# Gate and up products of a SwiGLU layer: one stationary tile for three token chunks in turn

## The chip, the cores and the metric

The kernel runs on one core of a Trainium2 chip. The metric is device time in microseconds (us) of one launch. Engines are named as in the profile: PE is TensorE (matmul), PEld its weight loads, DVE is VectorE, ACT is ScalarE, POOL is GpSimd, and SP issues the transfers.

## The reference, cut to what matters

One encoder layer runs on 512 prompt tokens and 1024 sample tokens with shared weights, everything in float32. The change lies in the feed-forward part alone, which works on all 1536 tokens at once:

```python
    h2 = rmsnorm(x, g_ffn) * (1 + scale2) + shift2
    ff = (jax.nn.silu(h2 @ w_gate) * (h2 @ w_up)) @ w_down     # D_MODEL = 1024, D_FF = 2816
    return x + gate2 * ff
```

## The kernel before, in words

The feed-forward part is the last stage (`second_half`). The normalized input h2 lies transposed in SBUF, 8 blocks of 128 channels by 1536 tokens, split into two parts that add up to the float32 value: `h_hi` and `h_lo`. Weights are split in the same way (`wff_hi`, `wff_lo`). A product of two split operands is three matmuls, hi by hi, hi by lo and lo by hi, all accumulated in one PSUM bank; the helper `mm3` (L95 to L99) issues them, so its lines L97, L98 and L99 stand for all such products in the profile. In a gate or up product the stationary operand of L97 and of L98 is the same weight block (`wff_hi`) and that of L99 is `wff_lo`; in a down product the stationary operand is `ff_hi` for L97 and L98.

The hidden width of 2816 is 22 blocks of 128. They are done two at a time in 11 pairs (`pair(j)`, L1745, on TensorE). A pair has six weight tiles, `TILES` (L1325): G0 (gate, first block), U0 (up, first block), G1, U1, and the two down tiles D0 and D1. The first four are done one after the other. For each of them the kernel before goes over the three chunks of 512 tokens (`for c`, L1750), and for each chunk over the 8 channel blocks (`for k`), three matmuls each: 24 matmuls in a chunk, 72 in a tile. Chunk c of a gate tile accumulates in bank c, chunk c of an up tile in bank 3 + c. When a chunk is complete, its last matmul raises `g_summed` or `u_summed`.

What follows a chunk: ACT takes the silu of a gate chunk into `scratch` (L1445). DVE multiplies an up chunk with it (L1568, `ff_raw`), ACT makes its high part (L1458, `ff_hi`), and DVE the low part (L1570, `ff_lo`, raises `ff_ready`). Both take the chunks in order, product and split of one before the product of the next.

Then come the down products: 24 groups n (12 token tiles by two halves of the 1024 output columns), six matmuls each, over both blocks of the pair. Group n writes bank (6 + n) mod 8. Before groups 0, 8 and 16 TensorE waits until the chunk that holds their tokens is ready for the second block of the pair (`ff_ready`, L1769); from group 2 it waits for all silus of the pair (L1775), from group 5 for all products (L1773), and from group 8 until DVE has gated group n - 8 (L1771). DVE gates each group (L1581), and POOL (L1683) or DVE (L1587) adds it to the residual. Before the gates of a pair DVE also splits the first weight tile of the next pair (`split_lo`, L1432), for which ACT makes the high part (L1428) once the transfer has landed; the transfer is issued when U1 is complete, since it takes the slot of that tile (`used`, L1378).

At the start of a gate or up tile TensorE waits for the tile's weights (`w_ready`), and at each chunk for its bank: for the gates of the last pair's down groups (L1756) in G0 and U0, for the silu of G0 in G1, and for the product of U0 in U1. In the first pair, chunks 0 and 1 of G0 are done earlier, between transposes (`gate_step`, L1721).

Of the kernel before, what the change touches and what calls it, by code (L numbers as in the profile page):

```python
# [24 lines left out]
KT = D // 128  # L25
T_PROMPT, T_SAMPLE = 512, 1024
T = T_PROMPT + T_SAMPLE
CH = 512
NCH = T // CH
# [65 lines left out]
def mm3(pe, out, lhs, rhs, start, stop):  # L95

    pe.matmul(out, lhs[0], rhs[0], start=start, stop=False)  # L97
    pe.matmul(out, lhs[0], rhs[1], start=False, stop=False)  # L98
    return pe.matmul(out, lhs[1], rhs[0], start=False, stop=stop)  # L99
# [1181 lines left out]
def second_half(nc, at, sem, banks, kept):  # L1281
# [10 lines left out]
    eps_t, h_hi, h_lo = kept.eps_t, kept.h_hi, kept.h_lo  # L1292
# [35 lines left out]
    g_summed, u_summed, silu_ready, product, ff_hi_s, ff_ready = (  # L1328
        sem("ff_" + n) for n in ("g_summed", "u_summed", "silu_ready", "product", "hi_s", "ready"))
# [25 lines left out]
    def waits_split(eng, n):  # L1355

        if on_pool(n):
            eng.wait_ge(split_pool, n // 2 + 1)
        else:
            eng.wait_ge(split_dve, n + 1 - min((n + 1) // 2, KT // 2))  # L1360

    with nc.Block() as block:
# [322 lines left out]
        @block.tensor  # L1685
        def _(pe):

            for t in range(TT):
                last = pe.matmul(banks[:, TB, 2 * t:2 * t + 2], sq_sum[:, 1, 128 * t:128 * t + 128],  # L1689
                                 ones_all[:, 0:2].bitcast(F32), start=True, stop=True)  # L1690
            last.then_inc(sq_summed, 1)

            def mix_out(m):
                n, t = divmod(m, TT)
                if t == 0 and n:
                    pe.wait_ge(wo_ready, n)
                if m >= NG:
                    pe.wait_ge(gated, m - NG + 1)
                elif m == 1:
                    pe.wait_ge(mix_rooted, 1)  # L1700
                for half in range(2):
                    for i in range(FT):
                        k, row = FT * half + i, FT * (1 - half) + i
                        last = mm3(pe, banks[:, m % NG, NO * half:NO * half + NO],
                                   (h_hi[:, k, 128 * t:128 * t + 128], h_lo[:, k, 128 * t:128 * t + 128]),
                                   (wo_hi[n % 2][:, row], wo_lo[n % 2][:, row]), i == 0, i == FT - 1)
                last.then_inc(o_summed, 1)

            def turn(n):
                c, k = divmod(n, KT)  # L1710
                pe.wait_ge(xn_dve, 3 * c + 3)
                pe.wait_ge(xn_act, c + 1)
                if n >= 2:
                    pe.wait_ge(t_ready, n - 1)
                elif n == 0:
                    pe.wait_ge(mix_rooted, 1)
                for i in range(4):
                    last = pe.transpose(banks[:, TB + n % 2, 128 * i:128 * i + 128], xn[:, i, 128 * k:128 * k + 128], ident[:])  # L1718
                last.then_inc(turned, 1)

            def gate_step(k, c):  # L1721

                if k == 0:
                    pe.wait_ge(w_ready, 1)
                    waits_split(pe, KT * c + KT - 2)
                    waits_split(pe, KT * c + KT - 1)
                    pe.wait_ge(gated, TT * OS)
                w = [part[:, 0].rearrange("p (k n) -> p k n", n=128) for part in (w_hi, w_lo)]
                last = mm3(pe, banks[:, c], (w[0][:, k], w[1][:, k]),
                           (h_hi[:, k, CH * c:CH * c + CH], h_lo[:, k, CH * c:CH * c + CH]), k == 0, k == KT - 1)  # L1730
                if k == KT - 1:
                    last.then_inc(g_summed, 1)
            for m in range(TT * OS - 4):
                mix_out(m)
            for i in range(4):
                mix_out(TT * OS - 4 + i)
                turn(2 * i)
                turn(2 * i + 1)
            for c in range(1, NCH):
                for k in range(KT):  # L1740
                    gate_step(k, c - 1)
                    turn(KT * c + k)
            waits_split(pe, KT * NCH - 1)

            def pair(j):  # L1745
                first = isinstance(j, int) and j == 0
                for i, (kind, f) in enumerate(TILES[:4]):
                    w = [part[:, i % 3].rearrange("p (k n) -> p k n", n=128) for part in (w_hi, w_lo)]
                    pe.wait_ge(w_ready, 6 * j + i + 1)
                    for c in range(2 if first and i == 0 else 0, NCH):  # L1750
                        if f == 0 and first:
                            if kind == UP:
                                pe.wait_ge(t_ready, NCH * KT)
                        elif f == 0:

                            pe.wait_ge(d_gated, DG * j - 5 + 3 * kind + c)  # L1756
                        elif kind == GATE:
                            pe.wait_ge(silu_ready, 6 * j + c + 1)
                        else:
                            pe.wait_ge(product, 6 * j + c + 1)  # L1760
                        for k in range(KT):
                            last = mm3(pe, banks[:, 3 * kind + c], (w[0][:, k], w[1][:, k]),
                                       (h_hi[:, k, CH * c:CH * c + CH], h_lo[:, k, CH * c:CH * c + CH]), k == 0, k == KT - 1)
                        last.then_inc((g_summed, u_summed)[kind], 1)
                pe.wait_ge(w_ready, 6 * j + 6)
                for n in range(DG):
                    t, half = divmod(n, 2)
                    if t % 4 == 0 and half == 0:
                        pe.wait_ge(ff_ready, 6 * j + 3 + t // 4 + 1)  # L1769
                    if n >= 8:  # L1770
                        pe.wait_ge(d_gated, DG * j + n - 7)  # L1771
                    elif n >= 5:
                        pe.wait_ge(product, 6 * j + 6)  # L1773
                    elif n >= 2:
                        pe.wait_ge(silu_ready, 6 * j + 6)  # L1775
                    elif first:
                        pe.wait_ge(squared, TT)
                    for f in range(2):
                        last = mm3(pe, banks[:, (6 + n) % 8],
                                   (ff_hi[:, f, 128 * t:128 * t + 128], ff_lo[:, f, 128 * t:128 * t + 128]),  # L1780
                                   [part[:, 1 + f, 512 * half:512 * half + 512] for part in (w_hi, w_lo)], f == 0, f == 1)
                    last.then_inc(d_summed, 1)
            pair(0)
            with pe.Fori(1, PAIRS) as j:
                pair(j)
# [73 lines left out]
```

## Time and profile before

| | us |
|---|---|
| three runs, median (lowest to highest) | 1932.93 (1932.72 to 1935.55) |
| profiled execution, span from first to last instruction | 1931.3 |
| what lies around the span, against the median | 1.6 |
| PE busy | 1848.6 (96%) |
| PEld busy | 1483.5 (77%) |
| DVE busy | 899.0 (47%) |
| ACT busy | 516.0 (27%) |
| POOL busy | 481.7 (25%) |

The profile is of one execution. Busy shares are averages over all stages; the feed-forward part takes the second half of the span, from 860 us on. A matmul's duration in the trace is longer than its distance to the next, since consecutive matmuls overlap in the pipeline, so the pace is read from start to start.

### The profile page before, as it was taken

How to read it: one execution, taken by the hardware profiler on the slowest of the kernel's cores; microseconds unless marked ns; L12 is line 12 of the kernel's file. 1: busy time of each engine (PE TensorE's matmuls, PEld its weight loads, DVE VectorE, ACT ScalarE, POOL GpSimd, SP SyncE). 2: the span in 40 equal slices, each digit the busy share in tenths (PEclk: the TensorE clock that was granted, in tenths of full speed). 3: DMA queues.
4: the chain of work that ended last, by engine and by line, in shares of the span. 5: the costliest groups of instructions: out<-in, count | busy, mean ns of one | idle time of the engine just before them, and what ended most of it. 6: DMA issues, size and time to landing. Idle time of an engine off the chain costs nothing.

```text
span 1931.3 us, 23585 instructions
## 1 busy us (share of the span) xinstructions
PE 1848.6 (96%) x8865; PEld 1483.5 (77%) x8865; DVE 899.0 (47%) x1378; ACT 516.0 (27%) x915; POOL 481.7 (25%) x415
## 2 busy tenths in 40 slices
PE   7699999979997799979999999999999999999999
PEld 2566888856666499968888888888888888888887
DVE  2743788157765824362525252525251515151515
ACT  3532333147763522451111111111111111101010
POOL 0300222034550413210404040404040404040404
PEclk9799999989997899989999999999999999999999
DMA  8264011051104051010111011111111101111113
GB/s 327 89 233 137 22 33 33 22 77 17 17 1 150 2 217 34 1 32 29 28 32 33 33 33 33 33 33 33 33 33 33 33 33 33 33 33 33 33 33 131
DMA packets 110370, 108.72 MB, mean 56 GB/s; under 512 B 19335, under 2 KB 87137, under 8 KB 110185
## 3 DMA queue, kind: packets, MB, share of 16 engines
q1 hardware_dynamic: 109353, 104.82, 17.9%
q0 software_dynamic: 960, 3.15, 0.4%
q8 instruction: 36, 0.59, 0.1%
q14 instruction: 21, 0.17, 0.0%
HBM read 98.50 MB, written 9.45 MB: 56 GB/s over the span
## 4 chain that ended last, share of the span: by engine, by line
PE 63%; DVE 2%; ACT 1%; issue 0%; ACTq 0%
PE banks L97 21%; PE banks L98 21%; PE banks L99 21%; DVE h_lo L1625 0%; DVE xn L1615 0%; DVE h_hi L1622 0%; PE banks L1689 0%; ACT t_second L1506 0%; ACT banks L1479 0%; PE banks L1718 0%; DVE mix_ring L1606 0%; DVE mix_ring L1603 0%; DVE wff_lo L1432 0%; ACT wff_hi L1428 0%; DVE ff_scratch L1581 0%
## 5 line engine op out<-in xcount | busy, mean ns | idle before, releaser
L1683 POOL TENSOR_TENSOR x<-x,ff_scratch 128x512 f32<-128x512 f32 x198 | 263.1, 1361 | 833.6 <-DVE ff_scratch L1581 833.0
L97 PE MATMUL banks<-h_hi,wff_hi 128*128 128x512 f32 x1056 | 413.8, 392 | 10.5 <-POOL h_lo L1670 5.7
L98 PE MATMUL banks<-h_lo,wff_hi 128*128 128x512 f32 x1056 | 412.0, 390 | 0.0
L99 PE MATMUL banks<-h_hi,wff_lo 128*128 128x512 f32 x1056 | 412.0, 390 | 0.0
L1432 DVE TENSOR_TENSOR wff_lo<-wff_raw,wff_hi 128x1024 fp32r<-128x1024 f32 x66 | 80.9, 1225 | 406.3 <-ACT wff_hi L1428 406.2
L97 PEld LDWEIGHTS banks<-h_hi,wff_hi 128*128 128x128 f32 x1056 | 198.9, 188 | 51.7 <-issue 8.8
L99 PEld LDWEIGHTS banks<-h_hi,wff_lo 128*128 128x128 f32 x1056 | 198.9, 188 | 41.5
L98 PEld LDWEIGHTS banks<-h_lo,wff_hi 128*128 128x128 f32 x1056 | 199.0, 188 | 40.4
L1581 DVE TENSOR_TENSOR ff_scratch<-banks,gate 128x512 f32<-128x512 f32 x264 | 177.2, 687 | 71.4 <-PE banks L99 47.0
L97 PE MATMUL banks<-wff_hi,ff_hi 128*128 128x512 f32 x528 | 205.4, 389 | 0.0
L98 PE MATMUL banks<-wff_lo,ff_hi 128*128 128x512 f32 x528 | 205.4, 389 | 0.0
L99 PE MATMUL banks<-wff_hi,ff_lo 128*128 128x512 f32 x528 | 205.4, 389 | 0.0
L1428 ACT ACTIVATE wff_hi<-wff_raw 128x1024 fp32r<-128x1024 f32 x66 | 70.0, 1060 | 438.8 <-DMA wff_raw<-in_w_up 354.1
L97 PE MATMUL banks<-h_hi,win_hi 128*128 128x512 f32 x384 | 151.3, 394 | 11.1 <-DVE win_lo L487 10.3
L98 PE MATMUL banks<-h_lo,win_hi 128*128 128x512 f32 x384 | 150.7, 393 | 0.0
L99 PE MATMUL banks<-h_hi,win_lo 128*128 128x512 f32 x384 | 150.6, 392 | 0.0
L817 POOL TENSOR_TENSOR m_ring<-mask,bias_pair 128x384 f32<-128x384 f32 (+1 forms) x96 | 90.2, 948 | 156.5 <-DMA mask<-in_masks 74.7
L99 PEld LDWEIGHTS banks<-wff_hi,ff_lo 128*128 128x128 f32 x528 | 99.1, 188 | 20.6
L97 PEld LDWEIGHTS banks<-wff_hi,ff_hi 128*128 128x128 f32 x528 | 99.1, 188 | 20.6
L98 PEld LDWEIGHTS banks<-wff_lo,ff_hi 128*128 128x128 f32 x528 | 99.1, 188 | 20.6
L97 PE MATMUL banks<-wo_hi,h_hi 128*128 128x256 f32 x384 | 110.1, 287 | 0.0
L98 PE MATMUL banks<-wo_lo,h_hi 128*128 128x256 f32 x384 | 109.7, 286 | 0.0
(174 smaller groups left out, 2505.4 us busy)
## 6 DMA issues: line engine op xcount, KB each, us to landing
ada_raw<-in_w_ada SPq DMA_DIRECT2D x16, 1024.0 KB, 7.1
wff_raw<-in_w_gate SPq DMA_DIRECT2D x22, 512.0 KB, 4.4
wff_raw<-in_w_up SPq DMA_DIRECT2D x22, 512.0 KB, 3.9
wff_raw<-in_w_down SPq DMA_DIRECT2D x22, 512.0 KB, 3.2
ada<-in_w_ada SPq DMA_DIRECT2D x4, 2048.0 KB, 12.8
win_raw<-in_w_in SPq DMA_DIRECT2D x16, 512.0 KB, 3.9
x_first<-in_x_sample SPq DMA_DIRECT2D x2, 2048.0 KB, 18.4
wo_raw<-in_w_o SPq DMA_DIRECT2D x4, 1024.0 KB, 9.2
```

Of the source, the lines that this page charges most:

```text
L97: pe.matmul(out, lhs[0], rhs[0], start=start, stop=False)
L98: pe.matmul(out, lhs[0], rhs[1], start=False, stop=False)
L99: return pe.matmul(out, lhs[1], rhs[0], start=False, stop=stop)
L817: pool.tensor_tensor(m_ring[:, u % 4, 0:n].rearrange("p (e x) -> p e x", e=rows), mask[:, k0:k0 + n].rearrange("p (e x) -> p e x", e=rows) ...
L1428: act.activation(w_hi[:, i % 3], w_raw[:, i % 3], ACT.Copy).then_inc(w_split_hi, 1)
L1432: dve.tensor_tensor(w_lo[:, i % 3], w_raw[:, i % 3], w_hi[:, i % 3].bitcast(F32), ALU.subtract).then_inc(w_ready, 1)
L1581: dve.tensor_tensor(scratch[:, n % 3], banks[:, (6 + n) % 8], gate2[:, REQ[t // 4], 512 * half:512 * half + 512], ALU.mult).then_inc(d_gat ...
L1683: pool.tensor_tensor(part, part, scratch[:, n % 3], ALU.add).then_inc(d_added, 1)
```

## The change

Inside a tile, the three chunks are no longer done one after the other. TensorE waits once, at the start of the tile, for what its last chunk waited for before. Then, for each channel block, it takes the high weight block against the high part of all three chunks, the same weight block against the low part of all three, and the low weight block against the high part of all three, each chunk into its own bank. The matmuls, their operands and the order of the sums in each bank are the same; the last matmuls of the three chunks are now the last three of the tile, and each raises the semaphore.

```diff
                     pe.wait_ge(w_ready, 6 * j + i + 1)
-                    for c in range(2 if first and i == 0 else 0, NCH):
+                    chunks = range(2 if first and i == 0 else 0, NCH)
+                    for c in chunks[-1:]:
                         if f == 0 and first:
                             if kind == UP:
                                 pe.wait_ge(t_ready, NCH * KT)
...
                             pe.wait_ge(silu_ready, 6 * j + c + 1)
                         else:
                             pe.wait_ge(product, 6 * j + c + 1)
-                        for k in range(KT):
-                            last = mm3(pe, banks[:, 3 * kind + c], (w[0][:, k], w[1][:, k]),
-                                       (h_hi[:, k, CH * c:CH * c + CH], h_lo[:, k, CH * c:CH * c + CH]), k == 0, k == KT - 1)
-                        last.then_inc((g_summed, u_summed)[kind], 1)
+                    for k in range(KT):
+                        for m, (part, h) in enumerate(((0, h_hi), (0, h_lo), (1, h_hi))):
+                            for c in chunks:
+                                last = pe.matmul(banks[:, 3 * kind + c], w[part][:, k], h[:, k, CH * c:CH * c + CH],
+                                                 start=k == 0 and m == 0, stop=k == KT - 1 and m == 2)
+                                if k == KT - 1 and m == 2:
+                                    last.then_inc((g_summed, u_summed)[kind], 1)
```

## Rows read from the trace of the kernel before

**Rows 1.** The page: the span, and busy time (share of the span) and instructions by engine.
```profile
span 1931.3 us, 23585 instructions
PE 1848.6 (96%) x8865; PEld 1483.5 (77%) x8865; DVE 899.0 (47%) x1378; ACT 516.0 (27%) x915; POOL 481.7 (25%) x415
```

**Rows 2.** Stretches: length, busy PE, PEld, DVE, ACT, POOL, then granted clock, DMA.
```profile
862.00:960.00 98.00, 98.00 (x434) 81.14 (x433) 36.72 (x48) 13.63 (x18) 24.08 (x18) 1.00 0.11 33
...
1744.00:1842.00 98.00, 98.00 (x434) 81.16 (x433) 37.20 (x48) 13.63 (x18) 23.98 (x18) 1.00 0.11 32
```

**Rows 3.** Groups by line, gate and up: busy us, mean ns | idle before, releaser.
```profile
L97 PE MATMUL banks<-h_hi,wff_hi 128*128 128x512 f32 x1056 | 413.8, 392 | 10.5 <-POOL h_lo L1670 5.7
...
L98 PEld LDWEIGHTS banks<-h_lo,wff_hi 128*128 128x128 f32 x1056 | 199.0, 188 | 40.4
```

**Rows 4.** Timeline (start us, duration us) of PE across the end of one U1.
```profile
1299.64 0.39 PE L97 MATMUL banks<-h_hi,wff_hi 128*128 128x512 f32 x1
...
1305.76 0.39 PE L97 MATMUL banks<-h_hi,wff_hi 128*128 128x512 f32 x1
1305.99 0.39 PE L98 MATMUL banks<-h_lo,wff_hi 128*128 128x512 f32 x1
1306.22 0.39 PE L99 MATMUL banks<-h_hi,wff_lo 128*128 128x512 f32 x1
1306.44 0.39 PE L97 MATMUL banks<-wff_hi,ff_hi 128*128 128x512 f32 x1
...
1312.34 0.39 PE L99 MATMUL banks<-wff_hi,ff_lo 128*128 128x512 f32 x1
```

**Rows 5.** Timeline where PE last starts again after a wait.
```profile
859.44 0.69 DVE L1625 TENSOR_TENSOR h_lo<-t_second,h_hi 128x512 fp32r<-128x512 f32 x1
...
860.19 0.50 PE L97 MATMUL banks<-h_hi,wff_hi 128*128 128x512 f32 x1 [2.06 <-DVE h_lo L1625]
860.30 0.19 PEld L98 LDWEIGHTS banks<-h_lo,wff_hi 128*128 128x128 f32 x1
```

**Rows 6.** Timeline of PE: the last matmul of the kernel.
```profile
1926.38 0.39 PE L99 MATMUL banks<-wff_hi,ff_lo 128*128 128x512 f32 x1
```

**Rows 7.** Timeline of PE in the output projection: matmuls of 256 columns.
```profile
685.90 0.28 PE L97 MATMUL banks<-wo_hi,h_hi 128*128 128x256 f32 x1
686.02 0.28 PE L98 MATMUL banks<-wo_lo,h_hi 128*128 128x256 f32 x1
686.14 0.28 PE L99 MATMUL banks<-wo_hi,h_lo 128*128 128x256 f32 x1
```

**Rows 8.** Timeline of DVE behind the U1 of rows 4.
```profile
1306.64 0.69 DVE L1568 TENSOR_TENSOR ff_raw<-banks,ff_scratch 128x512 f32<-128x512 f32 x1 [3.36 <-PE banks L99]
1308.03 0.69 DVE L1570 TENSOR_TENSOR ff_lo<-ff_raw,ff_hi 128x512 fp32r<-128x512 f32 x1 [0.70 <-ACT ff_hi L1458]
1311.81 1.22 DVE L1432 TENSOR_TENSOR wff_lo<-wff_raw,wff_hi 128x1024 fp32r<-128x1024 f32 x1 [3.08 <-ACT wff_hi L1428]
1312.95 1.88 DVE L1581 TENSOR_TENSOR ff_scratch<-banks,gate 128x512 f32<-128x512 f32 x3
```

**Rows 9.** Timeline of ACT in the same place.
```profile
1307.37 0.63 ACT L1458 ACTIVATE ff_hi<-ff_raw 128x512 fp32r<-128x512 f32 x1 [4.81 <-DVE ff_raw L1568]
1310.71 1.06 ACT L1428 ACTIVATE wff_hi<-wff_raw 128x1024 fp32r<-128x1024 f32 x1 [2.72 <-DMA wff_raw<-in_w_gate]
```

**Rows 10.** Timeline of DVE: the gate of down group 20 in that pair.
```profile
1335.62 0.68 DVE L1581 TENSOR_TENSOR ff_scratch<-banks,gate 128x512 f32<-128x512 f32 x1
```

**Rows 11.** Stretches around two waits of PE (columns as in rows 2).
```profile
845.00:846.00 1.00, 0.59 (x2) 0.52 (x3) 0.96 (x4) 0.72 (x1) 0.00 (x0) 0.60 0.00 0
...
852.00:853.00 1.00, 1.00 (x7) 0.85 (x6) 0.67 (x1) 0.47 (x1) 0.00 (x0) 0.99 0.00 0
...
860.00:861.00 1.00, 0.81 (x3) 0.67 (x4) 1.00 (x2) 0.38 (x1) 0.00 (x0) 1.00 0.00 0
```

**Rows 12.** Timeline of PE: the wait before the first of these stretches.
```profile
845.41 0.77 PE L97 MATMUL banks<-h_hi,wff_hi 128*128 128x512 f32 x1 [2.73 <-DVE h_lo L1625]
```

## The prediction

> **What bounds the kernel now.** I read the page first: TensorE is busy for 96% of the span and no other engine for more than 47% [rows 1]. An average says little, so I went on to stretches of 98 us, about a pair each, in the feed-forward part: in all ten TensorE is busy for the whole 98.00 us, at full granted clock (1.00, which is 2.4 GHz) [rows 2]. The groups by line say whether it waits anywhere: the gate and up products have 10.5 us of idle time before them in all [rows 3], and the waits of this kind all lie before 860.19 us, where the last ends [rows 5]. Then the timeline, from start to start, because the 392 ns of a single matmul [rows 3] overlap with the next one: from 1299.64 to 1312.34 there are 56 steps, 12.70 us, so 226.8 ns for a matmul, with no gap where U1 ends and the down products begin [rows 4]. From 860.30, where the first matmul gets going, to 1926.38 there are 4704 matmuls (11 pairs of 288 gate and up and 144 down, less the 48 that the first pair did earlier), which is 226.7 ns for each [rows 5, 6]. So the whole part is one stream of matmuls at a fixed pace, and its end sets the kernel's end. The change can win only by a shorter step, and it loses whatever gap it tears into the stream.
>
> **Part 1: the order of the stationary tiles, worth nothing.** The number of matmuls stays the same. In the order before, L98 uses the same stationary block as L97 just ahead of it, and only L99 brings a new one. If a repeated block came cheaper, L98 would follow L97 sooner. It doesn't: 1305.76, 1305.99, 1306.22, 1306.44, so 0.23, 0.23 and 0.22 us [rows 4]. L98 has its own weight load too, 1056 of them at 188 ns [rows 3]. Matmuls of half the width tell the same: 0.12 us after a repeated block and 0.12 after a new one [rows 7]. So the load is issued with every matmul, and what it adds to the step is the same whether or not the block was there. The step across a change of bank (1306.22 to 1306.44) is no longer and no shorter, so taking turns between three banks costs nothing either. I take zero; the bounds are minus 13.4 ns for each of 2408 matmuls (second rival) and zero.
>
> The Trainium skill speaks against this zero: "TensorE: Matmul & The Clock Gate", Step-by-step: what each phase is for, has the load as an instruction of its own so that one can load once and multiply repeatedly. By its Back-to-back issue gap, N/2.4 + 2.5 = 215.8 ns for 512 columns against the 226.8 measured here, a repeat would give back 11 ns, an estimate from that page of 26 us over those 2408. The trace does not agree, for the repeat that the kernel has already is not faster.
>
> **Part 2: chunk 0 is finished late, and the down products wait for it.** Before, chunk 0 of U1 was complete 48 matmuls ahead of the end of the tile, 10.9 us, and its product and split were done long before TensorE came to down group 0. Now all three chunks end with the last three matmuls. Count from the start of the last matmul of chunk 0, which is the third from the end. The chain behind it stands in the trace for chunk 2, the only one that had no cover. The matmul starts at 1306.22 [rows 4], DVE's product at 1306.64 (0.42 later) [rows 8], ACT's high part at 1307.37 (0.73) [rows 9], DVE's low part at 1308.03 (0.66), which takes 0.69 [rows 8]: 2.50 us. Then TensorE starts again. The trace has the same kind of start at 860.19: 0.05 us after the low part that it waited for (859.44 + 0.69), and the next load only 0.11 later, in which the first block is loaded without cover [rows 5]. So group 0 gets going at 2.66 us, where without the wait it would have at three steps, 0.68 us. The gap costs 1.98 us, once in each of 11 pairs: 21.8 us, all of it on the path that sets the end. Bounds from both sides: if the hand-offs took no time, the three durations alone (0.69 + 0.63 + 0.69) and the matmul's own 0.39 leave 2.40 - 0.68 = 1.72, so 18.9 us; and no gap can be gained here.
>
> **Part 3: the other waits that move, none of them last.** On the same scale DVE and ACT go on with chunk 1 and chunk 2 at 2.08 us each: chunk 1 is ready at 4.6, the last product at about 5.3, chunk 2 at 6.7. Group n starts at 2.66 + 1.36 n: group 5, which needs all products, at 9.5; group 8, which needs chunk 1, at 13.5; group 16 at 24.4. Queued behind these splits on ACT is the high part of the next pair's first tile: its transfer allowed a start 4.49 us after U1's last matmul [rows 4, 9], now ACT is free for it at about 6.0; with 1.06 and then 1.22 on DVE the gates begin at about 8.3 and group 0 is gated at 9.0, while group 8 needs it at 13.5. Measured from group 0, gates begin 5.6 us after it, where they began 6.5 after it before (1312.95 against 1306.44) [rows 4, 8], so DVE and POOL are no worse placed than they were. At the start of the next pair G0 now needs the gate of group 20 at once and not that of group 18: it ends at 1336.30 [rows 10], and 144 steps from 1306.44 lead to 1339.10, so 2.8 us are left. G1 needs the three silus of G0 and U1 the three products of U0, about 2 and 5 us of work, and each has a whole tile of 72 steps, 16.3 us, between. SP's transfers wait for the end of a tile in both kernels, and no instruction is added on its queue.
>
> **The sum.** 1931.3 [rows 1] + 21.8 = 1953.1 us of span. What lies around the span is 1.6 us against the median of the runs, so 1954.7; I forecast **1955 us**, 1.1% slower.
>
> **The rivals.**
> *The clock falls in the gap.* After a wait of 2.73 us the granted clock dropped [rows 12] and came back at 852; at 0.60 for one microsecond and 0.50 for six that is 3.4 us of work lost [rows 11]. If each of the 11 gaps did this: 1954.7 + 37.4 = 1992; if four of them: 1968. Against it: TensorE's idle time by the same reading would be 1.7 us (from 0.45 + 0.39 to 2.55), and after the longer wait of 2.06 [rows 5] the clock was still 1.00 [rows 11].
> *A repeated block does come cheaper, when the bank changes with it.* This is the rival on the other side: the trace has repeats only into the same bank. 512 columns at 2.4 GHz are 213.3 ns, so a step has 13.4 ns beside them (226.7; likewise 120 against 106.7 for 256 columns [rows 7]). In the new order 7 of 9 matmuls repeat the block before them: of the 3120 - 24 matmuls in tiles with three chunks, 2408. All saved: 32.3 us, 1922 us, faster. It decides from 9.1 ns a repeat (21.8 / 2408) on; below that the kernel is slower in spite of it. For it there is only the rule above; against it, that L98 saves nothing.
> *The gap does not open.* If down group 0 were not held up, or the order on the engine were not the one written, the time would be 1933. Against it: the wait stands ahead of all six matmuls of group 0, and nothing else is queued on TensorE in front of it.
>
> **How the numbers follow.** The forecast has 0.81, the clock 0.11, cheaper repeats 0.04, no gap 0.04. For a forecast like this the range runs from 18.9 us (1951.8, with a little for the spread of the runs: 1950) to what some lost clock adds: to 1968 with four of the gaps, which takes in about a third of the clock's 0.11. A kernel of this length can be told from no change by about 0.2%, 4 us. Slower by more: 0.81 + 0.11 = 0.92; within it: the 0.04 of no gap; faster: 0.04.
>
> **What would show it.** Right, if the stream has one gap of 1.7 to 1.8 us of idle in each of 11 pairs, ahead of down group 0, released by DVE's low part, at a granted clock of 1.00, and a step of 226.7 ns inside the tiles. Part 1 is wrong if steps inside a tile are shorter after a repeat, or longer after a bank change; part 2 if the gap's length differs or a matmul of another group waits; part 3 if TensorE waits at group 5 or 8 or at the start of a tile. A clock under 1.00 after the gaps would make the first rival true.

## The result and the profile after

The changed kernel takes 1962.15 us (median of 4 runs, 1960.18 to 1963.15) against 1934.14 us before (4 runs): a ratio of 1.0141, 95% interval 1.0128 to 1.0154. It is slower, by 28.0 us. The profiled execution, at 1960.18 us, is the fastest of its runs.

The page, with two of its groups by line, which answers to [rows 1] and [rows 3]:

```profile
span 1958.4 us, 23555 instructions
PE 1855.4 (95%) x8865; PEld 1483.9 (76%) x8865; DVE 894.6 (46%) x1378; ACT 510.2 (26%) x915; POOL 478.2 (24%) x415
...
L1765 PE MATMUL banks<-h_hi,wff_hi 128*128 128x512 f32 x1040 | 293.0, 389 | 2.1 <-DVE h_lo L1625 2.1
...
L97 PE MATMUL banks<-wff_hi,ff_hi 128*128 128x512 f32 x528 | 206.9, 392 | 19.9 <-DVE ff_lo L1570 18.1
```

The number of matmuls and weight loads is the same, 8865, and a load still goes with each of them. L1765 is the matmul of the new loop. New is the last row: TensorE stands idle for 19.9 us ahead of down products, where the same row of the page before has none:

```profile
L97 PE MATMUL banks<-wff_hi,ff_hi 128*128 128x512 f32 x528 | 205.4, 389 | 0.0
```

The waits of TensorE within the stage (line waited for, us in total, times, longest) are these; the second is the one at its start:

```profile
PE banks L97 <- DVE ff_lo L1570: 18.1, 10, 1.8
PE banks L1765 <- DVE h_lo L1625: 2.1, 1, 2.1
PE banks L97 <- issue: 1.8, 1, 1.8
```

Ten gaps of 1.81 us and one of 1.76, one in each pair. The one of 1.76 is the first pair's, for which the profile names no releaser ("issue"); the low part of its chunk 0 ended at 919.36, 0.07 us before the load with which TensorE goes on. The timeline of PE across the end of one U1, to be held against [rows 4]; "x3" is three matmuls in a row, and the third last of the tile, the one that completes chunk 0, is the first of them:

```profile
1316.10 0.84 PE L1765 MATMUL banks<-h_lo,wff_hi 128*128 128x512 f32 x3
1316.78 0.84 PE L1765 MATMUL banks<-h_hi,wff_lo 128*128 128x512 f32 x3
1319.43 0.47 PE L97 MATMUL banks<-wff_hi,ff_hi 128*128 128x512 f32 x1 [1.81 <-DVE ff_lo L1570]
1319.74 0.40 PE L98 MATMUL banks<-wff_lo,ff_hi 128*128 128x512 f32 x1
1319.97 0.39 PE L99 MATMUL banks<-wff_hi,ff_lo 128*128 128x512 f32 x1
```

DVE in the same place ([rows 8] before):

```profile
1317.21 0.69 DVE L1568 TENSOR_TENSOR ff_raw<-banks,ff_scratch 128x512 f32<-128x512 f32 x1 [10.24 <-PE banks L1765]
1318.59 0.69 DVE L1570 TENSOR_TENSOR ff_lo<-ff_raw,ff_hi 128x512 fp32r<-128x512 f32 x1 [0.69 <-ACT ff_hi L1458]
...
1323.53 1.22 DVE L1432 TENSOR_TENSOR wff_lo<-wff_raw,wff_hi 128x1024 fp32r<-128x1024 f32 x1 [0.26 <-ACT wff_hi L1428]
1324.67 1.88 DVE L1581 TENSOR_TENSOR ff_scratch<-banks,gate 128x512 f32<-128x512 f32 x3
```

and ACT ([rows 9] before):

```profile
1317.93 0.63 ACT L1458 ACTIVATE ff_hi<-ff_raw 128x512 fp32r<-128x512 f32 x1 [12.22 <-DVE ff_raw L1568]
```

and the weight load with which TensorE starts again:

```profile
1319.40 0.19 PEld L97 LDWEIGHTS banks<-wff_hi,ff_hi 128*128 128x128 f32 x1 [2.20 <-issue]
```

The chain reads as it was forecast: product 0.43 us after the matmul's start, high part 0.72 later, low part 0.66 later, 0.69 long, and then TensorE. Inside the tile three matmuls take 0.68 us, the step of before. So the pair is longer by the gap and by nothing else: the first down product starts 2.65 us after 1316.78 where three steps would be 0.68, and the step behind it (0.31) and the next few are a little long, which makes 2.06 us in all. The distance from one pair's first down product to the next says the same: 99.99 us from 1319.43 to 1419.42, where 432 steps of 0.2267 us are 97.93.

There is one more thing. Behind the gap at 1519.40 the steps double for 3 us (the first and the last row are the first down products of the pairs around it):

```profile
1419.42 0.47 PE L97 MATMUL banks<-wff_hi,ff_hi 128*128 128x512 f32 x1 [1.81 <-DVE ff_lo L1570]
...
1519.40 0.47 PE L97 MATMUL banks<-wff_hi,ff_hi 128*128 128x512 f32 x1 [1.81 <-DVE ff_lo L1570]
...
1520.75 0.63 PE L99 MATMUL banks<-wff_hi,ff_lo 128*128 128x512 f32 x1
1521.17 0.63 PE L97 MATMUL banks<-wff_hi,ff_hi 128*128 128x512 f32 x1
...
1523.73 0.47 PE L97 MATMUL banks<-wff_hi,ff_hi 128*128 128x512 f32 x1
...
1621.01 0.47 PE L97 MATMUL banks<-wff_hi,ff_hi 128*128 128x512 f32 x1 [1.81 <-DVE ff_lo L1570]
```

Stretches of the same trace (columns as in rows 2; the number after the five engines is the granted clock):

```profile
1318.00:1321.00 3.00, 1.57 (x7) 1.34 (x8) 1.71 (x3) 1.19 (x2) 0.00 (x0) 1.00 0.59 173
...
1520.00:1521.00 1.00, 1.00 (x5) 0.82 (x4) 0.45 (x1) 0.52 (x1) 0.00 (x0) 0.74 0.98 296
1521.00:1523.00 2.00, 2.00 (x6) 1.52 (x6) 1.30 (x3) 1.12 (x2) 0.00 (x0) 0.50 0.01 3
1523.00:1524.00 1.00, 1.00 (x4) 0.81 (x3) 0.75 (x2) 0.45 (x1) 0.00 (x0) 0.55 0.00 0
```

The clock fell to its lower level (0.50, 1.2 GHz) from about 1520.5 to 1523.9 (worked out from the shares of 0.74 and 0.55), behind one gap of the eleven; behind the gap at 1319.43 it did not. The next pair's down products begin 101.61 us after 1519.40 and not 99.99: 1.6 us is lost there, about half of the 3.4.

Where the time went, in the profiled executions: the stage runs from its first matmul to its last, 860.19 to 1926.38 before [rows 5, 6] and 862.99 to 1953.45 after, so 1066.19 and 1090.46 us, 24.3 more: eleven gaps, 22.6, and one fall of the clock, 1.6. The other 2.8 us of the 27.1 between the spans lie ahead of the stage, in code that is the same in both; the experiments show that this start moves from run to run.

### The profile page after: what moved, and what is told of

Same layout as the page of the kernel before. It is cut to its first block, busy times and chain, and to the rows that moved or that the text cites. A ratio compares the mean times of both kernels' runs of the same rounds, so it can differ in the third digit from the quotient of the medians.

```text
span 1958.4 us, 23555 instructions
## 1 busy us (share of the span) xinstructions
PE 1855.4 (95%) x8865; PEld 1483.9 (76%) x8865; DVE 894.6 (46%) x1378; ACT 510.2 (26%) x915; POOL 478.2 (24%) x415
## 4 chain that ended last, share of the span: by engine, by line
PE 62%; DVE 2%; ACT 1%; issue 0%; ACTq 0%
PE banks L1765 36%; PE banks L97 9%; PE banks L98 8%; PE banks L99 8%; DVE h_lo L1625 0%; DVE xn L1615 0%; DVE h_hi L1622 0%; DVE ff_lo L1570 0%; DVE ff_raw L1568 0%; ACT ff_hi L1458 0%; PE banks L1689 0%; ACT t_second L1506 0%; ACT banks L1479 0%; PE banks L1718 0%; DVE mix_ring L1606 0%
## 5 line engine op out<-in xcount | busy, mean ns | idle before, releaser
L1765 PE MATMUL banks<-h_hi,wff_hi 128*128 128x512 f32 x1040 | 293.0, 389 | 2.1 <-DVE h_lo L1625 2.1
L1765 PE MATMUL banks<-h_lo,wff_hi 128*128 128x512 f32 x1040 | 292.9, 389 | 0.0
L1765 PE MATMUL banks<-h_hi,wff_lo 128*128 128x512 f32 x1040 | 292.9, 389 | 0.0
L1765 PEld LDWEIGHTS banks<-h_hi,wff_hi 128*128 128x128 f32 x1040 | 195.2, 188 | 42.8 <-DVE h_lo L1625 2.3
L1765 PEld LDWEIGHTS banks<-h_hi,wff_lo 128*128 128x128 f32 x1040 | 195.2, 188 | 40.5
L1765 PEld LDWEIGHTS banks<-h_lo,wff_hi 128*128 128x128 f32 x1040 | 195.2, 188 | 40.5
L97 PE MATMUL banks<-wff_hi,ff_hi 128*128 128x512 f32 x528 | 206.9, 392 | 19.9 <-DVE ff_lo L1570 18.1
L1568 DVE TENSOR_TENSOR ff_raw<-banks,ff_scratch 128x512 f32<-128x512 f32 x66 | 45.3, 687 | 217.3 <-PE banks L1765 217.3
L97 PEld LDWEIGHTS banks<-wff_hi,ff_hi 128*128 128x128 f32 x528 | 99.5, 188 | 44.7 <-issue 24.2
L1458 ACT ACTIVATE ff_hi<-ff_raw 128x512 fp32r<-128x512 f32 x66 | 41.7, 632 | 320.8 <-DVE ff_raw L1568 320.8
```

What stands on the lines that cost most here:

```text
L1458: act.activation(ff_hi[:, f, CH * c:CH * c + CH], ff_raw[:, f, CH * c:CH * c + CH], ACT.Copy).then_inc(ff_hi_s, 1)
L1568: dve.tensor_tensor(part, banks[:, 3 + c], scratch[:, c], ALU.mult).then_inc(product, 1)
L1765: last = pe.matmul(banks[:, 3 * kind + c], w[part][:, k], h[:, k, CH * c:CH * c + CH], start=k == 0 and m == 0, stop=k == KT - 1 and m == 2)
```

## The experiments

My theory: the whole loss is the gap ahead of down group 0, which comes from when chunk 0 of U1 is signalled, and the clock that falls behind some gaps; the order of the matmuls is worth nothing. The rival: the order itself costs or gains, by turns between banks or by repeated weights. All times stand beside runs of the kernel before on the same chip.

**The new order in three tiles, the old one in U1.**

```diff
+                    if i == 3:
+                        order = [(k, m, c) for c in chunks for k in range(KT) for m in range(3)]
+                    else:
+                        order = [(k, m, c) for k in range(KT) for m in range(3) for c in chunks]
-                    for k in range(KT):
-                        for m, (part, h) in enumerate(((0, h_hi), (0, h_lo), (1, h_hi))):
-                            for c in chunks:
...
+                    for k, m, c in order:
```

> The changed order stays in G0, U0 and G1; U1 alone goes chunk by chunk again. Theory (the loss is only the gap ahead of down group 0, 2.05 us in each of 11 pairs, plus a clock that fell once behind one): no idle time ahead of down group 0, 1934 us as the kernel before, within 0.2%. Rival (the order of the matmuls itself, by its turns between banks or its repeated weights, costs or gains something in every tile): three quarters of the loss stay, about 1955 us, or, if repeats gain, a time under 1930 us.

Measured: 1934.18 us against 1934.66, ratio 1.0000 (0.9991 to 1.0009). Nearly the whole stage as one stretch: TensorE is busy for all of it.

```profile
862.00:1925.00 1063.00, 1063.00 (x4691) 880.15 (x4691) 400.39 (x522) 141.11 (x193) 259.75 (x196) 1.00 0.12 36
```

Three quarters of the new order are free, and with the gap the whole loss is gone. The stage takes 1066.16 us (861.25 to 1927.41).

**The old order with the new signals.** Here the matmuls stand as before, and only the semaphores come late (the one wait for the banks, at the start of a tile, stays as in the changed kernel):

```diff
+                    order = [(k, m, c) for c in chunks for k in range(KT) for m in range(3)]
+                    for n, (k, m, c) in enumerate(order):
...
+                        if n >= len(order) - len(chunks):
+                            last.then_inc((g_summed, u_summed)[kind], 1)
```

> The matmuls stand in the order of the kernel before, chunk by chunk, but the three chunks of a tile are signalled by the last three matmuls of the tile, as in the changed kernel. Theory (the loss comes from when a chunk is signalled, not from the order): the same gap, 2.65 us from the start of the third last matmul group to that of down group 0, and the time of the changed kernel, 1959 to 1965 us. Rival (the order costs): 1934 us.

Measured: 1963.61 us, 1.0148 (1.0134 to 1.0162). The same eleven gaps of 1.8 us, without any change of order. In this execution the clock fell behind five of them; one in the timeline of PE:

```profile
1216.44 0.47 PE L97 MATMUL banks<-wff_hi,ff_hi 128*128 128x512 f32 x1 [1.81 <-DVE ff_lo L1570]
...
1217.35 0.63 PE L97 MATMUL banks<-wff_hi,ff_hi 128*128 128x512 f32 x1
```

The stage takes 1097.02 us (859.98 to 1957.00), 30.8 more than before. Between this and the changed kernel's 24.3 lie four falls, so 1.64 us each, and 22.6 are left for the gaps, 2.06 each.

**Two doses: chunk 0 of U1 finished earlier, by 10 steps and by 4.** The new order, with the last one or two channel blocks of U1 chunk by chunk (`tail` is 2 or 1):

```diff
+                    tail = 2 if i == 3 else 0
+                    order = [(k, m, c) for k in range(KT - tail) for m in range(3) for c in chunks]
+                    order += [(k, m, c) for c in chunks for k in range(KT - tail, KT) for m in range(3)]
```

> The changed order, but in U1 the last two of the eight channel blocks go chunk by chunk, so that chunk 0 is complete 13 matmuls from the end of the tile and not 3: 10 steps of 0.2267 us, 2.27 us earlier. Theory: that covers the gap of 2.05 us, so 1934 us, within 0.2% of the kernel before. Rival (order costs in itself): near 1962 us less what two of the 32 blocks of a pair are worth.

> As the run before it, with only the last channel block of U1 going chunk by chunk: chunk 0 is complete 7 matmuls from the end, 4 steps or 0.91 us earlier. Theory: a gap that costs 2.05 - 0.91 = 1.14 us in each of 11 pairs, 12.5 us, so about 1946.5 us, with 0.9 us of idle time each and no fall of the clock. Rival (order costs): 1962 us.

Measured: 1934.64 us, 1.0000 (0.9991 to 1.0009), with no gap left in the trace, and 1948.07 us, 1.0070 (1.0057 to 1.0084). In the second the timeline of PE has eleven gaps of this size:

```profile
1311.32 0.39 PE L1767 MATMUL banks<-h_hi,wff_lo 128*128 128x512 f32 x1
1312.61 0.47 PE L97 MATMUL banks<-wff_hi,ff_hi 128*128 128x512 f32 x1 [0.91 <-DVE ff_lo L1570]
```

The stage is 12.8 us longer than before, 1.16 for a gap, and the clock fell behind none. So at both doses the loss follows the moment at which chunk 0 is complete, and 10 steps are enough to have it all back.

**No repeated stationary block, and nearly nothing but repeats.** First the kernel before with its three products in another order, then the two-block kernel above with the high weight part throughout (it takes hi by hi twice and leaves out lo by hi):

```diff
-                            last = mm3(pe, banks[:, 3 * kind + c], (w[0][:, k], w[1][:, k]),
...
+                            for m, (part, h) in enumerate(((0, h_hi), (1, h_hi), (0, h_lo))):
```

```diff
-                        part, h = ((0, h_hi), (0, h_lo), (1, h_hi))[m]
+                        part, h = ((0, h_hi), (0, h_lo), (0, h_hi))[m]
```

> The kernel before, chunk by chunk, with the three products of a block in the order hi by hi, lo by hi, hi by lo: no gate or up matmul finds the stationary block that the one ahead of it used (before: every third did, in the changed kernel seven of nine). Theory (a repeat is worth nothing, the load costs the same with every matmul): a step of 0.2267 us and 1934 us, within 0.2%. Rival (a repeat saves something): slower than 1934 us; 13.4 ns for each of 1040 lost repeats would make it 1948 us.

> The changed kernel with the last two blocks of U1 chunk by chunk (which has no gap), and with the high weight part as stationary operand in all three products, so that eight of nine gate and up matmuls repeat the block ahead; this leaves out the product with the low part of the gate and up weights. Theory: the step stays 0.2267 us, 1934 us, within 0.2%. Rival (a repeat into another bank is cheaper): down to 1934 - 35 us, if all of the 13.4 ns beside the 512 columns go.

Measured: 1934.61 us, 0.9997 (0.9988 to 1.0006), and 1934.52 us, 0.9997 (0.9988 to 1.0006). The timeline of PE without repeats:

```profile
1399.71 0.39 PE L1763 MATMUL banks<-h_hi,wff_hi 128*128 128x512 f32 x1
1399.94 0.39 PE L1763 MATMUL banks<-h_hi,wff_lo 128*128 128x512 f32 x1
1400.17 0.39 PE L1763 MATMUL banks<-h_lo,wff_hi 128*128 128x512 f32 x1
1400.39 0.39 PE L1763 MATMUL banks<-h_hi,wff_hi 128*128 128x512 f32 x1
```

and with eight repeats in nine, into changing banks, the stage as one stretch:

```profile
862.00:1925.00 1063.00, 1063.00 (x4691) 880.19 (x4691) 399.79 (x522) 141.06 (x193) 261.42 (x197) 1.00 0.12 36
```

The steps are the same 0.23, the stage takes 1066.19 and 1066.15 us, and there are as many weight loads, 4691 beside 4691 matmuls, as busy as ever. A repeat saves nothing, from none to nearly eight in nine (in the last two blocks of U1 it is two in three).

**Other work in the gap.** The changed kernel, with the matmuls of down groups 0 and 1 that don't need U1 put ahead of the wait (`down(n, f)` issues the three matmuls of group n for block f of the pair):

```diff
+                pe.wait_ge(ff_ready, 6 * j + 3)
+                down(0, 0)
+                down(1, 0)
                 for n in range(DG):
...
                         pe.wait_ge(ff_ready, 6 * j + 3 + t // 4 + 1)
...
+                    if n >= 2:
+                        down(n, 0)
+                    down(n, 1).then_inc(d_summed, 1)
```

> The changed kernel, with the six matmuls of down groups 0 and 1 that use the first block of the pair put ahead of the wait for chunk 0 of U1: 6 steps, 1.36 us of other work in the gap. Theory: the gap shrinks from 2.05 to 0.69 us, 7.6 us in all, so 1942 us, with 0.45 us of idle time each and no fall of the clock. Rival (the cost lies in the order inside the tiles): 1962 us.

Measured: 1942.19 us, 1.0036 (1.0022 to 1.0049). The gap in the timeline of PE, eleven times:

```profile
1312.93 0.39 PE L99 MATMUL banks<-wff_hi,ff_lo 128*128 128x512 f32 x1
1313.68 0.50 PE L97 MATMUL banks<-wff_hi,ff_hi 128*128 128x512 f32 x1 [0.36 <-DVE ff_lo L1570]
```

The stage is 7.4 us longer than before (862.86 to 1936.49), 0.68 for a gap, as expected (the idle time is 0.36 and not 0.45); no fall of the clock.

**A longer gap.** Twice: down group 0 waits for two chunks; and DVE does three products before the first low part.

```diff
-                        pe.wait_ge(ff_ready, 6 * j + 3 + t // 4 + 1)
+                        pe.wait_ge(ff_ready, 6 * j + 3 + max(t // 4, 1) + 1)
```

```diff
                         dve.tensor_tensor(part, banks[:, 3 + c], scratch[:, c], ALU.mult).then_inc(product, 1)
+                    for c in range(NCH):
+                        n = 3 * f + c
+                        part = ff_raw[:, f, CH * c:CH * c + CH]
                         dve.wait_ge(ff_hi_s, 6 * j + n + 1)
```

> The changed kernel, with down group 0 waiting for chunks 0 and 1 of U1 and not for chunk 0 alone: 2.00 us more in each gap, 3.8 us of idle time, 4.05 us of cost, 44.6 us in all. This asks what the granted clock does behind a longer gap; it fell behind 1 of 11 and 5 of 11 gaps of 1.8 us and behind none of 0.9 us. If it falls no more often than that: 1979 to 1987 us. If it falls behind every gap: 1.6 us each more, 1996 us, or more than that if it stays low for longer than 3.2 us.

> The changed kernel, with DVE doing the products of all three chunks of an up tile first and their low parts after that, so that the low part of chunk 0 comes about 0.6 us later: gaps of 2.4 us of idle time, between the 1.8 us behind which the clock fell now and then and the 3.7 us behind which it fell each time. Theory: 0.6 us more in each of 11 gaps, 6.6 us, so about 1969 us with as many falls as the changed kernel has, and up to 1985 us if the clock falls behind every gap.

Measured: 2001.86 us, 1.0350 (1.0334 to 1.0365), and 1975.39 us, 1.0214 (1.0200 to 1.0228). The first, timeline of PE:

```profile
1435.56 0.84 PE L1765 MATMUL banks<-h_hi,wff_lo 128*128 128x512 f32 x3
1440.10 0.68 PE L97 MATMUL banks<-wff_hi,ff_hi 128*128 128x512 f32 x1 [3.71 <-DVE ff_lo L1570]
```

and stretches around its first gap, which ends at 919.80, and behind its second, which ends at 1024.03:

```profile
918.00:920.00 2.00, 0.20 (x1) 0.23 (x2) 1.30 (x3) 0.63 (x1) 0.00 (x0) 0.50 0.64 190
920.00:924.00 4.00, 4.00 (x10) 3.13 (x11) 2.81 (x4) 1.58 (x2) 0.15 (x1) 0.50 0.00 0
924.00:926.00 2.00, 2.00 (x8) 1.61 (x8) 0.69 (x1) 0.00 (x0) 1.19 (x2) 0.79 0.00 0
...
1024.00:1027.00 3.00, 2.97 (x7) 2.39 (x8) 2.05 (x3) 1.58 (x2) 0.00 (x0) 0.50 0.00 0
1027.00:1028.00 1.00, 1.00 (x5) 0.77 (x5) 1.00 (x2) 0.00 (x0) 0.00 (x0) 0.88 0.00 0
```

The clock falls at all eleven gaps, but not alike. At the first it falls within the gap, at about 918.0, and stays low for 6.8 us, until about 924.8; so it is at six of them. At the other five it falls just before or behind the gap's end and is low for 3.4 us, as at the second: there it is back at about 1027.2. The stage is 67.8 us longer than before; eleven gaps with 1.90 us more idle time are 11 x 3.96 (2.06 + 1.90) = 43.6, so 24.2 are left, 2.2 for each fall on the average. The measured time is the last case of the expectation, more than 1996 us. The second kernel, where PE starts again after its first gap:

```profile
917.59 0.77 PE L97 MATMUL banks<-wff_hi,ff_hi 128*128 128x512 f32 x1 [2.17 <-issue]
918.15 0.63 PE L98 MATMUL banks<-wff_lo,ff_hi 128*128 128x512 f32 x1
```

With the products first the idle time is 2.22 us in the other ten gaps (expected 2.4; the low part came 0.4 later, not 0.6), the clock fell behind nine of eleven, and the 41.5 us by which the stage is longer are 11 x 2.47 = 27.2 and 1.6 for each fall.

**The changed kernel again.**

> The changed kernel as it is, once more, beside the kernel before. This gives a second profile of it. Theory (22.6 us of gaps, and 1.6 us for each gap behind which the clock falls): 11 gaps of 1.81 us of idle time and 2.05 us of cost again, with another number of falls (1 so far here, 5 in the kernel with late signals), and a profiled span equal to the start of the stage plus 1066.2 + 22.6 + 1.6 for each fall, plus 5.0 us behind the last matmul. Rival (the 2.8 us by which the stage began later are part of the change): it begins at 863 us again, and not at 857 to 861.5 as in the other kernels.

Measured: 1961.96 us, 1.0137 (1.0122 to 1.0153). The waits of TensorE in the stage, behind its start, are the same as in the first profile, 18.1 us in ten gaps and 1.8 in one, and the clock fell behind three of them: 27.6 us more in the stage (861.86 to 1955.65), where 22.6 + 3 x 1.64 is 27.5. The stage began at 861.86, not at 863; over twelve profiles of this study, all with the same code ahead of it, it began between 859.87 and 862.99. So the 2.8 us ahead of the stage are a spread and no part of the change. The range that the expectation gives for the other kernels, 857 to 861.5, was wrong: the profiles at hand had 859.87 to 862.86.

The falls together:

| idle time of one gap, us | clock fell behind | lost by each fall, us |
|---|---|---|
| 0.36 (other work in the gap) | 0 of 11 | |
| 0.90 (last block by chunk) | 0 of 11 | |
| 1.81 (changed kernel, twice) | 1 and 3 of 11 | 1.64 |
| 1.81 (old order, late signals) | 5 of 11 | 1.64 |
| 2.22 (products first) | 9 of 11 | 1.6 |
| 3.71 (two chunks) | 11 of 11 | 2.2 |

In the five profiles whose stage has no gap (the kernel before, U1 by chunk, the last two blocks by chunk, no repeats, nearly all repeats) the clock fell nowhere in the stage, so the falls belong to the gaps. Which of several equal gaps loses the clock, no run here explains.

No experiment points to a version that beats the kernel before. With the gap closed, its step is the same whatever the order, so its 1934 us come back and nothing more.

## Why the prediction was right, and where it was off

The forecast was 1955 us in a range of 1950 to 1968, and slower; it came to 1962.15. Of the signs that it named, the place, the number and the releaser of the gaps came true, and the step inside the tiles. Two did not: the idle time is 1.81 us where it had 1.7 to 1.8, and the clock was under 1.00 behind one and three of the eleven gaps, so that by its last sentence the first rival is true in part.

- **Part 1, the order is worth nothing:** shown. No repeats, a third, seven and eight in nine give 0.2267 us a step and, without a gap, the same time within 0.1%. The Trainium skill, "TensorE: Matmul & The Clock Gate", Step-by-step: what each phase is for, has that one may load once and multiply repeatedly. Turning the loops alone does not bring that about here: each of these float32 matmuls has its own load in the trace, whatever stood ahead of it. A matmul issued without a load was not tried.
- **Part 2, one gap in each pair ahead of down group 0:** shown, by undoing it (U1 by chunk), by making it without the change of order (late signals), and by two doses. Its size was 2.06 us and not 1.98, since the start after the wait is dearer: 0.12 us from the end of the low part to the load (1319.28 to 1319.40), where I had read 0.05 from the one such place in the trace, and the few steps behind it are long too, which the sum had left out. That makes 22.6 us where the sum had 21.8.
- **Part 3, no other wait:** right. TensorE waits nowhere else in the stage, and the gates of the down products begin 5.2 us after group 0 (1324.67 against 1319.43; I had 5.6).
- **The sum** failed by a term that was not in it. The stage loses 24.3 us in one profile and 27.6 in the other, and the difference to the gaps' 22.6 is the clock. I had this as the first rival, with all gaps or four of them and 3.4 us each; what happens is a few of them at 1.64 each. The step that failed is its "against it": that one wait of 2.06 us with the clock at 1.00 behind it speaks for gaps of 1.7. That same wait at the start of the stage kept the clock in all twelve profiles, and gaps of 1.81 behind U1 lost it in 9 of 33. One row at one place is no frequency. The price was off as well: the 3.4 us came from one fall in another place, where the clock was low for almost seven microseconds [rows 11, 12]; behind the gaps of 1.81 us it was low for 3.4 us in all nine cases, which cost 1.6. Both lengths occur behind the gaps of 3.71 us; what decides between them stays open. So the range held in part by luck: its upper end had room for four falls at 3.4 us, and what came were one and three, in the two profiles, at about half of that.

The medians agree with this: 28.0 and 27.2 us are 22.6 and about three falls (worked out; the unprofiled runs show neither their falls nor the start of their stage). From the sum's 1954.7 to the 1962.15 it is 7.4 us: 1.2 lie in the kernel before, which took 1934.14 in the later runs and 1932.93 in those at hand, 0.8 in the gaps, and the 5.4 left are about three falls.

The Trainium skill, "TensorE: Matmul & The Clock Gate", A second HAM failure mode: psum-queue depth-cycling, has that frequent short idle times between groups of matmuls can make the clock go back and forth. The traces agree on the short idle times, from gaps of 1.8 us on (at 0.9 us no fall was seen); but here they are not frequent, one in about 100 us.

The other two rivals, cheaper repeats and no gap, are both refuted, by the runs without and with repeats and by the eleven gaps in the trace.

## What to carry to other kernels

Before loops on TensorE are turned so that one weight tile serves several outputs, ask when the first output is complete and who waits for it: here all outputs ended together, and the chain of three small operations behind the first lay bare. Look in the trace whether a repeated stationary operand makes any step shorter; if it doesn't, repeats win nothing. If the order is wanted all the same, let the last few steps finish the outputs one by one, as many as the chain behind the first is long: here 10 steps of 0.23 us hid a gap of 2.06 us, and 4 did not.

## What I had not expected of the hardware

Even a short idle time of TensorE can be paid for twice: a gap of 1.81 us, 2.06 us of time by itself, lost another 1.64 us by the lower clock in 9 of 33 cases, one of 2.22 in 9 of 11, and one of 0.90 in none, in a stream that is dense on both sides. And the same kernel has another number of falls from run to run (1 and 3 in its two profiles). Its times do not spread wider for that: 3.0 and 2.5 us from the lowest to the highest, where the runs of the kernel before beside them spread over 2.8 and 3.3.
